# Pairing the attention's score and value matmuls on TensorE's queue

## The chip, the cores and the metric

The kernel runs on the eight cores of one Trainium2 chip. Each core computes 128 of the 1024 tokens, with a halo of 64 earlier ones, and reads every weight for itself; the cores exchange nothing. The metric is the device time in microseconds (us) of the slowest core.

## The reference, cut to what matters

One layer of pooling mixer with its MLP, then one layer of windowed attention with its MLP, all in float32:

```
kv = rms_norm(h, norm_kv_g) @ w_kv + b_kv          # one shared K/V, 4 groups of 64
q  = hn @ w_q + b_q                                # 16 heads of 64, 4 per K/V group
s  = q . k over a band of 2 chunks of 64 keys, * 64**-0.5, + rel_bias, masked
m  = max(max(s), sink);  p = exp(s - m);  p = p / (sum(p) + exp(sink - m))
h  = h + (p @ v) @ w_o + b_o
h  = h + (relu(hn2 @ w_up)**2) @ w_down            # 1024 -> 4096 -> 1024
out = rms_norm(h, norm_f_g)
```

## The kernel before

**Weights.** All large weights come as one stream of 148 pieces of 128x1024 float32 (512 KB), two pieces per transfer, into a ring of 10 raw slots (L284 to L289). The kernel multiplies at float32 accuracy with operands split in two halves: for each piece ScalarE (ACT) rounds a high half (`split_hi`, L344) and VectorE (DVE) subtracts it to get the low half (`split_lo`, L943), into a ring of 9 split slots. `split_hi` of a piece waits until TensorE (PE) has multiplied with the piece nine before it (semaphore `multiplied`); SyncE (SP) issues a transfer only when `split_lo` has finished with both raw slots that it overwrites (`w_lo`, L287). In order the pieces are: up and down weights of layer 0, keys, queries, values (V, 2 pieces), output projection (O, 8 pieces, one for each `output_chunk`), up (UP1, 32) and down (DOWN1, 32) of layer 1.

**Order.** Every engine runs a list written out by hand, strictly in that order, and waits on semaphores. The attention's lists are at L797 to L845 (PE), L490 to L517 (ACT) and L1112 to L1131 (DVE).

**Attention.** The work is in four half groups, a = 0..3, with i = a // 2 (which 8 heads) and n = a % 2 (which 64 queries). For each one:

- `scores(a)` on PE (L737): four matmuls of keys by queries, on 64 of the array's rows each (L751), into PSUM banks 4 and 5 (a even) or 0 and 1 (a odd);
- `logits(a)` on DVE: scale and bias out of PSUM (L1088, L1091), and the row maximum (L1094);
- `exponentials(a)` on ACT (L469), four rows of work with their sums;
- `softmax(a)` on DVE: reciprocal and product (L1099, L1101);
- `transpose_probs(a)` on PE (L763), all into bank 6, then `copy_probsT(a)` on ACT (L477) into one of two buffers;
- `weighted_values(a)` on PE (L777), on 64 of the array's columns each, which waits for `copy_probsT(a)` (`pT_copied`);
- `output_high(a)` on ACT (L486), which waits for `weighted_values(a)` (`pv_full`), and `output_low(a)` on DVE (L1107), which give the operand of the output projection. `output_chunk(0)` to `(3)` need a = 0 and 1, `output_chunk(4)` to `(7)` all four.

Around them stand `transpose_queries` (L734), the three-pass matmuls of the value chunks (`value_chunk(n, c)`, L691 to L693), and `transpose_stream(0)`, `(1)` (L787), the transposes of the residual, which wait for the last `logits` because they take banks 0 and 1.

The part of ACT's list that matters behind `exponentials(3)` reads: `split_hi(O + 6)`, `output_high(2)`, `split_hi(O + 7)`, `copy_stream(0)`, `copy_probsT(3)`, `split_hi(UP1)`, `output_high(3)`, `copy_stream(1)`, then five more `split_hi`. DVE's reads: `softmax(3)`, `split_lo(O + 6)`, `output_low(2)`, `split_lo(O + 7)`, `output_low(3)`, then `split_lo` of UP1, UP1 + 1 and UP1 + 2.

After the attention PE does `output_chunk(4)` to `(7)`, transposes the new residual (`transpose_h3`, L852) for the second MLP, and runs UP1 (L892 to L897) and DOWN1 (L691 to L693).

Of the kernel before, what the change touches and what calls it, by code (L numbers as in the profile page):

```python
# [31 lines left out]
DC = D // P  # L32
# [87 lines left out]
def trunk(nc, x_tok, bands_in_ap, cols_in, pool_w_in, weights, b_v, norm_f_g, rel_bias,  # L120
          one_hot_in, ident_in, out):
    ctx = ExitStack()
    with ctx:
# [3 lines left out]
        def sem(name):  # L127
            return ctx.enter_context(nc.semaphore(name))
# [88 lines left out]
        def score_banks(a):  # L217
            return (4, 0)[a % 2]
# [4 lines left out]
        def sqT_bank(b):  # L223
# [12 lines left out]
        multiplied = sem("multiplied")  # L236
# [16 lines left out]
        k_copied, k_summed, k_scaled, k_out, v_full, v_out = (  # L253
            sem(n) for n in ("k_copied", "k_summed", "k_scaled", "k_out", "v_full", "v_out"))
# [320 lines left out]
        def _(pe):  # L575
# [112 lines left out]
            def three_passes(dst, x_hi, x_lo, p, w, start, stop):  # L688

                pe.wait_ge(w_lo, p + 1)  # L690
                pe.matmul(dst, x_hi, split[:, p % SPLIT, 0, w], start=start, stop=False)  # L691
                pe.matmul(dst, x_lo, split[:, p % SPLIT, 0, w], start=False, stop=False)  # L692
                return pe.matmul(dst, x_hi, split[:, p % SPLIT, 1, w], start=False, stop=stop)  # L693

            def query_chunk(half, c):

                pe.wait_ge(kvq_lo, c + 1)
                return three_passes(Q_OUT[half], q_acts[:, c, 0:TOK], q_acts[:, c, TOK:2 * TOK],
                                    (Q0, Q1)[half] + c // 2, slice(c % 2 * HB, (c % 2 + 1) * HB), c == 0,
                                    c == DC - 1)  # L700

            def value_chunk(n, c):

                return three_passes(bank[VALUES + n][:, 0:KV_D], acts[:, c, CHUNK * n:CHUNK * n + P],
                                    acts[:, c, L0 + CHUNK * n:L0 + CHUNK * n + P], V + c // 4,
                                    slice(c % 4 * KV_D, (c % 4 + 1) * KV_D), c == 0, c == DC - 1)
# [23 lines left out]
            def transpose_queries(half):  # L730
                pe.wait_ge(q_out[half], 1)
                for g in range(GROUP):
                    tile = GROUP * half + g
                    mm = pe.transpose(Q_T[half][:, g * P:(g + 1) * P], q[:, tile * P:(tile + 1) * P], ident[:, :])  # L734
                mm.then_inc(qT_full, 1)

            def scores(a):  # L737

                i, n = a // 2, a % 2
                first_bank = score_banks(a)  # L740
                if a == 0:
                    pe.wait_ge(k_out, 2)
                if a == 1:
                    pe.wait_ge(k_scaled, 1)
                pe.wait_ge(qT_out, i + 1)
                if a >= 2:
                    pe.wait_ge(logits_done, a - 1)
                for s in range(2):
                    rows = slice(HEAD_DIM * s, HEAD_DIM * (s + 1))
                    for pr in range(2):  # L750
                        mm = pe.matmul(bank[first_bank + s][:, pr * BAND:(pr + 1) * BAND],  # L751
                                       qT[rows, i, n, 2 * pr:2 * pr + 2, :].rearrange("p g t -> p (g t)"),
                                       kT[rows, i, CHUNK * n:CHUNK * n + BAND], start=True, stop=True)
                mm.then_inc(scores_full, 1)

            def transpose_probs(a):
                pe.wait_ge(probs_done, a + 1)
                if a == 0:
                    pe.wait_ge(qT_out, 2)
                else:  # L760
                    pe.wait_ge(pT_copied, a)
                for s in range(4):
                    mm = pe.transpose(PROBS_T[:, s * P:(s + 1) * P], probs[:, a, s, 0:BAND], ident[:, :])  # L763
                mm.then_inc(pT_full, 1)

            def weighted_values(a):
                i, n = a // 2, a % 2
                pe.wait_ge(pT_copied, a + 1)
                if a < 2:
                    pe.wait_ge(v_out, a + 1)  # L770
                if a == 0:
                    pe.wait_ge(q_out[1], 1)
                elif a >= 2:
                    pe.wait_ge(logits_done, 3)
                for s in range(2):
                    k = 2 * i + s
                    mm = pe.matmul(PV[a][HEAD_DIM * s:HEAD_DIM * (s + 1), 0:256],  # L777
                                   v[:, n, k * HEAD_DIM:(k + 1) * HEAD_DIM],
                                   probsT[:, a % 2, s * 256:(s + 1) * 256], start=True, stop=True)
                mm.then_inc(pv_full, 1)  # L780

            def transpose_stream(e):

                pe.wait_ge(h2_biased, DC)
                pe.wait_ge(logits_done, 4)
                for d in range(4 * e, 4 * e + 4):
                    mm = pe.transpose(bank[H_T + e][:, (d % 4) * P:(d % 4 + 1) * P], hT[:, d, HALO:L0],  # L787
                                      ident[:, :])
                mm.then_inc(hT_full, 1)

            def output_chunk(c, halves=(0, 1)):
                for e in halves:
                    mm = three_passes(bank[O_OUT + e], o_acts[:, c, 0:TOK], o_acts[:, c, TOK:2 * TOK], O + c,
                                      slice(e * HB, (e + 1) * HB), c == 0, c == DC - 1)
                return mm
# [14 lines left out]
            query_chunk(1, 6)  # L810
            query_chunk(1, 7).then_inc(multiplied, 1)
            scores(0)
            transpose_queries(1)
            scores(1)
            pe.wait_ge(down_summed, DC)
            value_chunk(0, 0)
            value_chunk(0, 1)
            scores(2)
            for c in range(2, 5):
                value_chunk(0, c)  # L820
            scores(3)
            for c in range(5, DC):
                mm = value_chunk(0, c)
            mm.then_inc(v_full, 1)
            transpose_probs(0)
# [4 lines left out]
            for c in range(4, DC):  # L830
                mm = value_chunk(1, c)
            mm.then_inc(multiplied, 1)
            weighted_values(0)
            transpose_stream(0)
            weighted_values(1)
            transpose_probs(2)
            transpose_stream(1)
            pe.wait_ge(o_lo, 2)
            output_chunk(0).then_inc(multiplied, 1)
            weighted_values(2)  # L840
            output_chunk(1).then_inc(multiplied, 1)
            transpose_probs(3)
            output_chunk(2).then_inc(multiplied, 1)
            weighted_values(3)
            output_chunk(3).then_inc(multiplied, 1)  # L845

# [30 lines left out]
            for b in range(8):  # L877
# [3 lines left out]
                for m in range(4):  # L881
# [6 lines left out]
                    for cc in range(2):  # L888
                        c = 2 * m + cc
# [5 lines left out]
                    for cc in range(2):  # L895
                        c = 2 * m + cc
# [380 lines left out]
```

## Time and profile before

| | us |
|---|---|
| two timed runs | 318.84 and 339.9 (median 329.37) |
| profiled execution | 318.88 |
| its span, slowest core (core 1) | 317.1 |
| spans of the eight cores | 315.3 to 317.1 |
| PE busy | 306.1 (97%) |
| DVE busy | 250.7 (79%) |
| ACT busy | 219.2 (69%) |
| DMA | 82.84 MB, mean 261 GB/s |

The profiled execution spends 318.88 us in all, of which 317.1 us lie between the first and the last instruction of the slowest core. Busy shares are averages over the whole kernel; the attention takes only the stretch from about 189 to 209 us.

### The profile page before, as it was taken

To read this page: it belongs to the slowest core of one execution; us is meant where nothing else is said; L and a number is where in the kernel's file an instruction comes from. 1 tells how busy PE (TensorE), PEld (TensorE's weight loads), DVE (VectorE), ACT (ScalarE), POOL (GpSimd) and SP (SyncE) were. 2 spreads that over 40 slices of the span, in tenths; PEclk is the share of its full clock that TensorE was granted. 3 is DMA by queue.
4 is the path that set the end of the run, shared out by engine and by line. 5 is a ranking of instruction groups with operands and counts; after the bars stand their busy time and mean duration, and the time that the engine had idled before them with its cause. 6 is when DMAs were issued, how large, how long until landed. Compare 5 with 4: busy or idle time off the path is not lost.

```text
span 317.1 us, 4978 instructions; the slowest of 8 cores (315.3 to 317.1 us)
## 1 busy us (share of the span) xinstructions
PE 306.1 (97%) x1896; PEld 280.9 (89%) x1896; DVE 250.7 (79%) x341; ACT 219.2 (69%) x347; POOL 8.3 (3%) x23
## 2 busy tenths in 40 slices
PE   5899999999999999999999999999999999999992
PEld 3899999999999999999999878778888878999962
DVE  0169899999999767786766789788998878787774
ACT  3455877876667565667556588787999989667552
POOL 3000000101000000000002000000000000000000
PEclk9999999999999999999999999999999999999997
DMA  6995979799999987566655976087899999999901
GB/s 181 315 345 197 327 246 291 251 251 291 309 360 308 254 266 261 198 221 248 239 206 221 236 259 252 10 270 252 277 307 336 315 348 345 338 344 342 338 27 66
DMA packets 12519, 82.84 MB, mean 261 GB/s; under 512 B 1584, under 2 KB 2080, under 8 KB 2896
## 3 DMA queue, kind: packets, MB, share of 16 engines
q1 hardware_dynamic: 11888, 80.54, 75.7%
q0 software_dynamic: 608, 1.99, 3.5%
q8 instruction: 15, 0.25, 0.3%
q14 instruction: 8, 0.07, 0.1%
HBM read 81.21 MB, written 1.31 MB: 260 GB/s over the span
## 4 chain that ended last, share of the span: by engine, by line
PE 53%; issue 41%; DMA 2%; DVE 1%; ACT 0%; SPq 0%; POOL 0%; POOLq 0%; DVEq 0%
PE banks L621 28%; PE banks L628 18%; DMA x<-in_x_tok 2%; PE banks L600 2%; PE banks L612 1%; PE banks L683 1%; DVE acts L962 1%; PE banks L691 1%; PE banks L692 1%; PE banks L693 1%; PE banks L589 1%; PE banks L684 0%; DVE hT L968 0%; POOL rstd L327 0%; ACT h L570 0%
## 5 line engine op out<-in xcount | busy, mean ns | idle before, releaser
L943 DVE TENSOR_TENSOR split<-raw,split 128x1024 fp32r<-128x1024 f32 x148 | 176.8, 1221 | 33.1 <-ACT split L344 32.5
L344 ACT ACTIVATE split<-raw 128x1024 fp32r<-128x1024 f32 x148 | 151.4, 1052 | 42.2 <-PE banks L628 27.1
L621 PE MATMUL banks<-acts,split 128*128 128x384 f32 x256 | 50.7, 340 | 0.3 <-DVE acts L962 0.3
L621 PE MATMUL banks<-sq,split 128*128 128x384 f32 x256 | 50.9, 341 | 0.0
L621 PEld LDWEIGHTS banks<-acts,split 128*128 128x128 f32 x256 | 43.5, 189 | 1.0 <-DVE acts L962 0.6
L621 PEld LDWEIGHTS banks<-sq,split 128*128 128x128 f32 x256 | 43.5, 189 | 0.0
L628 PEld LDWEIGHTS banks<-sq,split 128*128 128x128 f32 x256 | 33.1, 191 | 0.0
L628 PE MATMUL banks<-sq,split 128*128 128x192 f32 x256 | 33.1, 272 | 0.0
L628 PEld LDWEIGHTS banks<-acts,split 128*128 128x128 f32 x256 | 32.6, 191 | 0.0
L628 PE MATMUL banks<-acts,split 128*128 128x192 f32 x256 | 32.6, 271 | 0.0
L691 PE MATMUL banks<-split,sq 128*128 128x256 f32 (+1 forms) x96 | 31.0, 323 | 0.6 <-DVE split L943 0.5
L693 PE MATMUL banks<-split,sq 128*128 128x256 f32 (+1 forms) x96 | 30.7, 320 | 0.0
L692 PE MATMUL banks<-split,sq 128*128 128x256 f32 (+1 forms) x96 | 30.6, 318 | 0.0
L892 PE MATMUL banks<-split,acts 128*128 128x512 f32 x64 | 25.8, 403 | 0.0
L893 PE MATMUL banks<-split,acts 128*128 128x512 f32 x64 | 25.0, 391 | 0.0
L691 PEld LDWEIGHTS banks<-split,sq 128*128 128x128 f32 x96 | 18.1, 188 | 3.4 <-DVE split L943 1.9
L897 PE MATMUL banks<-split,acts 128*128 128x512 f32 x64 | 19.7, 390 | 0.0
L692 PEld LDWEIGHTS banks<-split,sq 128*128 128x128 f32 x96 | 18.1, 189 | 1.4
L693 PEld LDWEIGHTS banks<-split,sq 128*128 128x128 f32 x96 | 18.0, 188 | 1.4
L394 ACT ACTIVATE sq<-tmp_s 128x384 fp32r<-128x384 f32 x16 | 8.4, 527 | 13.8 <-DVE tmp_s L997 13.8
L897 PEld LDWEIGHTS banks<-split,acts 128*128 128x128 f32 x64 | 12.0, 188 | 2.7
L892 PEld LDWEIGHTS banks<-split,acts 128*128 128x128 f32 x64 | 12.0, 188 | 2.3
(143 smaller groups left out, 347.1 us busy)
## 6 DMA issues: line engine op xcount, KB each, us to landing
raw<-in_weights SPq DMA_DIRECT2D x74, 1024.0 KB, 8.1
pool_w<-in_pool_w SPq DMA_DIRECT2D x1, 1024.0 KB, 10.0
x<-in_x_tok SPq DMA_DIRECT2D x2, 448.0 KB, 5.4
diag_dram<-diag POOLq DMA_DIRECT2D x1, 768.0 KB, 12.5
bias<-diag_dram POOLq DMA_DIRECT2D x2, 256.0 KB, 13.0
gf_row<-in_norm_f_g POOLq DMA_DIRECT2D x1, 512.0 KB, 9.8
bands<-in_bands SPq DMA_DIRECT2D x2, 168.0 KB, 7.2
out_y<-h SPq DMA_DIRECT2D x1, 320.0 KB, 2.3
```

The source lines that it names most:

```text
L344: act.activation(split[:, p % SPLIT, 0, :], raw[:, p % RAW, :], ACT.Copy).then_inc(w_hi, 1)
L394: act.activation(sq0[:, f:f + 2, 0:L0], tmp_s[:, pair % 2, 0:2 * L0].rearrange("p (a n) -> p a n", a=2), ACT.Copy).then_inc(up_hi, 1)
L600: mm = pe.matmul(banks[:, DIFF + g, (c % 2) * L0 + t * OUT_T:(c % 2) * L0 + (t + 1) * OUT_T], x[:, t, c * P:(c + 1) * P], bands_r[:, t, g ...
L621: pe.matmul(dst[:, 0:2 * L0], hi[:, c, :], moving[:, c, :], start=first and c == 0, stop=False)
L628: mm = pe.matmul(dst[:, 0:L0], lo[:, c, :], moving[:, c, 0:L0], start=False, stop=last and c == 7)
L691: pe.matmul(dst, x_hi, split[:, p % SPLIT, 0, w], start=start, stop=False)
L692: pe.matmul(dst, x_lo, split[:, p % SPLIT, 0, w], start=False, stop=False)
L693: return pe.matmul(dst, x_hi, split[:, p % SPLIT, 1, w], start=False, stop=stop)
L892: pe.matmul(dst, acts1[:, c, 0:TOK], hi[:, cc, :], start=c == 0, stop=False)
L893: pe.matmul(dst, acts1[:, c, TOK:2 * TOK], hi[:, cc, :], start=False, stop=False)
L897: mm = pe.matmul(dst, acts1[:, c, 0:TOK], lo[:, cc, :], start=False, stop=c == DC - 1)
L943: dve.tensor_tensor(split[:, p % SPLIT, 1, :], raw[:, p % RAW, :], split[:, p % SPLIT, 0, :].bitcast(F32), ALU.subtract).then_inc(w_lo, 1)
```

## The change

Only PE's list changes, with one wait. `scores(1)` now directly follows `scores(0)`, ahead of `transpose_queries(1)`; its own wait for `k_scaled` is dropped (the wait of `scores(0)` for `k_out` comes after that event). `scores(2)` and `scores(3)` follow each other behind six value chunks, where two and five stood ahead of them. `transpose_stream(0)` moves ahead of `weighted_values(0)`, which `weighted_values(1)` then follows directly; `transpose_stream(1)` moves ahead of `transpose_probs(2)`. `transpose_probs(3)` moves from behind `output_chunk(1)` to ahead of it, and `weighted_values(2)` moves from ahead of `output_chunk(1)` to behind `output_chunk(2)`, next to `weighted_values(3)`. ACT's, DVE's, SP's and GpSimd's lists are as before.

```diff
@@ -740,8 +740,6 @@
                 if a == 0:
                     pe.wait_ge(k_out, 2)
-                if a == 1:
-                    pe.wait_ge(k_scaled, 1)
                 pe.wait_ge(qT_out, i + 1)
@@ -810,16 +808,14 @@
             scores(0)
+            scores(1)
             transpose_queries(1)
-            scores(1)
             pe.wait_ge(down_summed, DC)
-            value_chunk(0, 0)
-            value_chunk(0, 1)
+            for c in range(6):
+                value_chunk(0, c)
             scores(2)
-            for c in range(2, 5):
-                value_chunk(0, c)
             scores(3)
-            for c in range(5, DC):
+            for c in range(6, DC):
                 mm = value_chunk(0, c)
             mm.then_inc(v_full, 1)
             transpose_probs(0)
@@ -830,17 +826,17 @@
             mm.then_inc(multiplied, 1)
+            transpose_stream(0)
             weighted_values(0)
-            transpose_stream(0)
             weighted_values(1)
+            transpose_stream(1)
             transpose_probs(2)
-            transpose_stream(1)
             pe.wait_ge(o_lo, 2)
             output_chunk(0).then_inc(multiplied, 1)
+            transpose_probs(3)
+            output_chunk(1).then_inc(multiplied, 1)
+            output_chunk(2).then_inc(multiplied, 1)
             weighted_values(2)
-            output_chunk(1).then_inc(multiplied, 1)
-            transpose_probs(3)
-            output_chunk(2).then_inc(multiplied, 1)
             weighted_values(3)
             output_chunk(3).then_inc(multiplied, 1)
```

## Rows read from the trace of the kernel before

**Rows 1.** Stretches, core 1: busy us by engine, PE clock, DMA share, GB/s.

```profile
221.20:224.00 2.80, 2.80 (x14) 2.29 (x14) 2.80 (x3) 2.77 (x5) 0.00 (x0) 1.00 0.25 59
264.00:284.00 20.00, 20.00 (x131) 18.06 (x130) 16.30 (x16) 14.63 (x17) 0.00 (x0) 1.00 1.01 339
```

**Rows 2.** Waits from 213 us on: total us, times, longest.

```profile
ACT split L344 <- DMA raw<-in_weights: 13.4, 15, 1.4
PEld banks L691 <- DVE split L943: 1.9, 3, 0.8
```

**Rows 3.** Timeline by 221 us: start, us, engine, line, operation.

```profile
217.81 0.60 PE L852 MATMUL banks<-ident,h 128*128 128x128 f32 x4
219.93 2.35 DVE L943 TENSOR_TENSOR split<-raw,split 128x1024 fp32r<-128x1024 f32 x2
221.17 0.33 SPq L288 DMA_DIRECT2D raw<-in_weights  x1
```

**Rows 4.** Timeline of the scores, 189 to 193 us, PE and its loads.

```profile
189.28 0.72 PE L751 MATMUL banks<-kT,qT 64*128 64x128 f32 x8
...
190.19 0.66 PE L734 MATMUL banks<-ident,q 128*128 128x128 f32 x4 [0.19 <-ACT q L495]
...
190.78 0.53 PEld L751 LDWEIGHTS banks<-kT,qT 64*128 64x128 f32 x8 [0.17 <-issue]
...
191.43 0.39 PE L691 MATMUL banks<-split,acts 128*128 128x256 f32 x1
...
192.33 0.72 PE L751 MATMUL banks<-kT,qT 64*128 64x128 f32 x8
```

**Rows 5.** Timeline: logits(2), the last logits, values, the first output chunk.

```profile
196.04 0.28 DVE L1088 SCALAR_TENSOR_TENSOR probs<-banks,bias_first 128x128 f32<-128x128 f32 x1
...
198.73 0.69 DVE L1094 TENSOR_REDUCE neg_max<-probs 128x4 f32<-128x516 f32 x1
...
199.91 0.65 PE L777 MATMUL banks<-probsT,v 128*64 128x256 f32 x4
...
202.68 0.50 PE L691 MATMUL banks<-split,o_acts 128*128 128x512 f32 x1
```

**Rows 6.** Timeline of the second half groups, 204 to 211 us.

```profile
204.27 0.65 PE L777 MATMUL banks<-probsT,v 128*64 128x256 f32 x4
...
204.74 0.69 DVE L1101 TENSOR_TENSOR probs<-probs,inv_denom 128x512 f32<-128x512 f32 x1
...
205.35 0.36 ACT L486 ACTIVATE o_acts<-banks 128x256 fp32r<-128x256 f32 x1
...
206.36 0.60 PE L763 MATMUL banks<-ident,probs 128*128 128x128 f32 x4
...
207.03 0.59 ACT L477 ACTIVATE probsT<-banks 128x512 f32<-128x512 f32 x1
...
208.29 0.65 PE L777 MATMUL banks<-probsT,v 128*64 128x256 f32 x4
208.87 0.50 PE L691 MATMUL banks<-split,o_acts 128*128 128x512 f32 x1
208.99 0.38 ACT L486 ACTIVATE o_acts<-banks 128x256 fp32r<-128x256 f32 x1 [0.41 <-PE banks L777]
...
209.40 0.43 DVE L1107 TENSOR_TENSOR o_acts<-banks,o_acts 128x256 fp32r<-128x256 f32 x1 [1.24 <-ACT o_acts L486]
...
210.38 0.40 PE L691 MATMUL banks<-split,o_acts 128*128 128x512 f32 x1
```

**Rows 7.** Timeline of PE's first idle stretches, core 4.

```profile
8.65 0.99 PE L589 MATMUL banks<-ident,x 112*128 112x112 f32 x8 [2.39 <-DMA x<-in_x_tok]
```

**Rows 8.** The same, core 1.

```profile
8.79 1.75 PE L589 MATMUL banks<-ident,x 112*128 112x112 f32 x8 [2.29 <-DMA x<-in_x_tok]
```

**Rows 9.** The 11 us behind it, columns as in rows 1: core 4, then core 1.

```profile
9.00:20.00 11.00, 10.67 (x50) 10.49 (x49) 3.00 (x8) 4.22 (x11) 0.74 (x2) 0.53 0.99 326
9.00:20.00 11.00, 11.00 (x49) 11.00 (x49) 2.75 (x8) 4.35 (x11) 0.74 (x2) 1.00 1.00 331
```

## The prediction

> **What bounds the kernel now.** I read the stretches first, to see which resource is full where. From 264 to 284 us the DMA engines are busy for the whole time at 339 GB/s, and so is PE; from 221.2 to 224 us the DMA share is 0.25 [rows 1]. The waits say who is short: behind 213 us ACT's rounding of weight pieces waits 13.4 us in total for transfers, while PE waits only three times for a split piece, 1.9 us together [rows 2]. So the second MLP runs at the pace of the weight stream, with PE just as fast. The timeline around 221 us shows what starts that stream: PE transposes the last residual columns at 217.81, DVE makes the operands out of them and then the low half of piece UP1 + 5 at 219.93, and SP issues the next transfer when that is done, at 221.17 [rows 3]. The DMA engines were nearly empty by then [rows 1] and stay full afterwards. Whatever moves PE before 217.81 thus moves both the stream and PE's own work by the same amount, and so the end. The attention is where PE's order sets the time.
>
> **The change part by part.** The profiled execution took 318.88 us, 317.1 us of it span. Its time is that of the lower of the two timed runs (318.84); the median of 329.37 lies halfway to the other one, so I sum against 318.88.
>
> *Scores 0 and 1.* Before, `scores(0)` starts at 189.28, the queries' transposes wait for ACT's `q` until 190.19, `scores(1)` starts at 190.78 and its eight loads take 0.53, with 0.17 idle before and 0.65 from its start to the next block's [rows 4]. After, `scores(1)` fits at 189.81, the transposes start at 189.81 + 0.65 = 190.46, 0.27 later, and the value chunks at about 191.0, 0.4 earlier. PE gains the 0.17 + 0.12 of one change of array shape and fills the wait. ACT copies the transposed queries up to 0.2 later. The dropped wait costs nothing either way: `k_out` is later than `k_scaled`.
>
> *Scores 2 and 3.* Two value chunks took 0.90 (191.43 to 192.33) [rows 4], so six take at most 2.7, and `scores(2)` starts by 193.8, `scores(3)` by 194.4. DVE reads them only from 196.04 on [rows 5], since it is still at its own list. Later scores are covered by that; without the cover each would delay the softmax by its 1 to 1.5 us. PE gains another 0.2 to 0.3, so that it finishes the value chunks near 199.15 instead of 199.9.
>
> *Stream before values.* `transpose_stream(0)` now comes first and waits for the last `logits`, which end at 198.73 + 0.69 = 199.42, on DVE's path. PE starts it at about 199.5, `weighted_values(0)` at 200.1 and `(1)` at 200.65. Before, all four blocks between 199.91 and 202.68 took 2.77 [rows 5]; they now end near 202.1, but `output_chunk(0)` needs DVE's `output_low(1)`. I take 202.3, a gain of 0.4.
>
> *Probs 3 ahead of output chunk 1.* This is the first new wait. `softmax(3)` ends at 204.74 + 0.69 = 205.43 [rows 6]; its chain (the transposes of probs 2, ACT's copy and exponentials) starts within 0.1 of before. `output_chunk(0)` with its lead-out took 204.27 - 202.68 = 1.59, so PE is free at 203.9 and stands until 205.5: 1.6 us, with both output chunks queued behind the waiting transposes. Before, `weighted_values(2)` and `output_chunk(1)` covered this.
>
> *Values 2 and 3 together.* This is the second new wait and the larger. Transposes and one output chunk took 208.29 - 206.36 = 1.93, another chunk takes 1.51 (208.87 to 210.38) less the change of shape [rows 6], so `weighted_values(2)` starts at 205.5 + 1.93 + 1.45 = 208.9, where it started at 204.27. `weighted_values(3)` behind it waits for `copy_probsT(3)`. That copy stands in ACT's list behind `output_high(2)`, which waits for `weighted_values(2)`. ACT cannot pass it: from the values' start to `output_high` are 208.99 - 208.29 = 0.70, and from `output_high(2)` through `split_hi(O + 7)` and `copy_stream(0)` to the end of `copy_probsT(3)` are 207.03 + 0.59 - 205.35 = 2.27 [rows 6]. So `weighted_values(3)` starts at 208.9 + 0.70 + 2.27 + 0.05 = 211.9 instead of 208.29. PE stands for 2.4 us of it. The queues behind: on ACT `split_hi(O + 7)`, on DVE `output_low(2)` and the low halves of O + 7 and UP1, and on SP three transfers that wait for these low halves. All of them move by about 4 us, in a stretch whose DMA engines have room [rows 1].
>
> *What is late next.* `output_chunk(3)` starts 0.58 after the values, at 212.5, and ends at 214.0. `output_chunk(4)` then needs `output_low(3)`: ACT gets to `output_high(3)` behind `split_hi(UP1)`, about 1.05 after the copy, near 212.95, and DVE is done 209.40 + 0.43 - 208.99 = 0.84 later, at 213.8 [rows 6]. It just misses being a wait. `output_chunk(4)` thus starts at 214.0 to 214.1 instead of 210.38, 3.7 later. DVE's three low halves of UP1 now start behind 213.8 instead of at 209.8, so the first half of the residual may be 4.2 to 4.4 late instead of 3.7.
>
> *Sum.* The two stalls cost 1.6 + 2.4 = 4.0, and what came before gains 0.4, with 0.1 for one change of shape less: 3.6 to 3.7. Carried to the transposes at 217.81 and the transfer of 221.17 [rows 3], it moves the end to 318.88 + 3.7 = **322.6 us**, 1.2% slower. Bounds: if the stream of weights were not delayed with PE, PE would absorb its 1.9 [rows 2], which leaves +1.8; with DVE's later halves it is +4.4. With some 0.3% between executions that gives 320 to 324.5 for this case alone.
>
> **The rivals.**
>
> *A, the clock falls* (slower by over 2%). On core 4 PE idled 2.39 us in the opening [rows 7] and its granted clock was then 0.53 over the next 11 us, which is the 1.2 GHz level for most of it, and took 11 x 0.47 = 5.2 us from its matmuls. Core 1 idled 2.29 us [rows 8] and stayed at 1.00 [rows 9]. The second stall is as long as these, and a shorter one stands 3.5 us before it, in work that is otherwise dense, which speaks against. If one core drops there, its output chunks and the first up chunks run at half pace before the transfer of 221.17: 3 to 5.2 more, 325.6 to 327.8 us. It decides from the point where the stall ends, near 212, and the slowest core counts. I give it 0.17. The Trainium skill, "TensorE: Matmul & The Clock Gate", section "Why this matters for your kernels", says that idle gaps between bursts of matmuls send the clock back to its lower level, which speaks against this change; core 1's opening shows that a gap of this size need not.
>
> *B, the saved shape changes reach the end* (not slower). Each pairing joins two blocks and saves about 0.29 [rows 4]; four pairings and the filled wait of 0.26 are 1.4, and the time is 317.5 us. It would need the two stalls to be absent, so that `copy_probsT(3)` did not come behind `output_high(2)`. The lists say that it does. 0.05. By the Trainium skill, "TensorEngine Tiling (Array Packing)", section "Key Properties", changing the tiling mode drains the engine; the 0.17 and 0.12 around the scores fit such a drain, and this alone would make the change a gain.
>
> *C, the stalls are absorbed* (no change). If the stream's start at 221.17 were early enough for the MLP, the 1.9 us of PE's waits and a faster stream could take in most of the 3.7: 319 to 320 us. Against it stands the stream that is full to the end [rows 1] and ACT's waits for it [rows 2]. 0.10.
>
> **How the numbers follow.** Forecast 0.68, A 0.17, B 0.05, C 0.10. Two percent, about what a measurement of this kernel tells from no change, are 6.4 us: below 312.5 and above 325.3. Nothing here comes near the lower bound but an error of kind: 0.02. Above the upper one lies A, and a tail of the forecast in which a further wait follows: 0.20 together. Within 2%: 0.78. The range takes in the forecast, A and nearly all of C, and leaves out B: 318.5 to 328.
>
> **What would show it.** PE has an idle stretch of about 1.6 us in front of the last L763 block, released by DVE's L1101, and one of about 2.4 us between the last two L777 blocks, released by ACT's L477, 3 us apart in their starts; `output_chunk(0)` starts 0.3 to 0.5 earlier; the transposes of 217.81 and the transfer of 221.17 come 3.5 to 4.4 later; the stretches behind have PE clock 1.00 and the same DMA share. A core with a clock under 1.00 behind 212 us would show A. The prediction is wrong if PE doesn't stand between the two L777 blocks, or if the transfer of 221.17 keeps its time.

## The result and the profile after

The comparable runs of the changed kernel take 1.0172 times those of before (95% interval 1.0139 to 1.0205), which is 5.5 us on 318.9; the profiled execution took 324.94 us against 318.88. The median of all eleven timed runs, 333.93 us against 319.5, stands outside my range, since in eight of them some cores ran at a granted clock of 0.84 to 0.93 over the whole run; the ratio leaves such runs out, and where nearly all runs of a comparison, those of before included, were of this kind (experiments 1 to 8), the medians only stand side by side and the traces decide. The forecast was 322.6 us, 3.7 more than before. It was wrong: 3.7 is what the cores lost whose clock stayed up, and most cores lost another 1.5.

Two rows from the list of cores of the changed kernel:

```profile
core 3: 319.6 us, clock 0.995
core 4: 323.1 us, clock 0.992
```

**The stalls.** PE's waits on core 4 of the changed kernel between 195 and 218 us; before, it had none there:

```profile
PE banks L775 <- ACT probsT L477: 2.4, 1, 2.4
PE banks L761 <- DVE probs L1097: 1.6, 1, 1.6
PE banks L785 <- DVE neg_max L1090: 0.6, 1, 0.6
```

(Lines behind 743 are two to four lower than before: L761 is the transposes of probs, L775 the weighted values, L785 the stream, L848 the residual's transposes.) Core 4's timeline shows the first wait and each link of the second, larger one:

```profile
205.93 0.66 PE L761 MATMUL banks<-ident,probs 128*128 128x128 f32 x4 [1.57 <-DVE probs L1097]
...
209.32 0.65 PE L775 MATMUL banks<-probsT,v 128*64 128x256 f32 x4
210.02 0.38 ACT L486 ACTIVATE o_acts<-banks 128x256 fp32r<-128x256 f32 x1 [4.14 <-PE banks L775]
210.31 1.05 ACT L344 ACTIVATE split<-raw 128x1024 fp32r<-128x1024 f32 x1
...
211.25 0.59 ACT L481 ACTIVATE h<-banks 128x512 f32<-128x512 f32 x1
...
211.73 0.60 ACT L477 ACTIVATE probsT<-banks 128x512 f32<-128x512 f32 x1
...
212.38 1.12 PE L775 MATMUL banks<-probsT,v 128*64 128x256 f32 x4 [2.40 <-ACT probsT L477]
...
223.39 0.60 PE L848 MATMUL banks<-ident,h 128*128 128x128 f32 x4
...
226.75 0.33 SPq L288 DMA_DIRECT2D raw<-in_weights  x1
```

Read it downward: values 2 at 209.32, `output_high(2)` 0.70 later (ACT had stood for 4.14 us with everything behind it), a split, the copy of the stream, the copy of probs 3, and only then values 3, 3.06 us behind values 2. The last row but one answers to 217.81 and the last to 221.17 in [rows 3].

**The clock.** The block of values 3 takes 1.12 us here where it took 0.65 in [rows 6]. Core 4's stretches (columns as in [rows 1]) say why:

```profile
210.00:212.40 2.40, 0.02 (x2) 0.02 (x2) 1.44 (x2) 2.38 (x5) 0.00 (x0) 0.97 0.00 0
212.40:216.00 3.60, 3.60 (x11) 2.34 (x12) 2.25 (x4) 3.33 (x5) 0.00 (x0) 0.54 0.22 66
216.00:221.00 5.00, 5.00 (x25) 4.08 (x24) 3.62 (x4) 3.55 (x6) 0.00 (x0) 1.00 0.82 298
```

PE did nothing for 2.4 us, and then ran at a granted 0.54, nearly all of it the 1.2 GHz level, before it was back at 2.4 GHz. On core 6 the clock fell a little later, so that values 3 still took 0.65 us; the loss was the same. Its two stretches (TensorE alone: us, PE busy, PE clock, DMA share, GB/s):

```profile
210.30:212.40 2.10, 2.04 (x9) 0.90 0.37 59
212.40:214.50 2.10, 2.10 (x6) 0.50 0.93 394
```

Core 3 stood just as long as core 4 and kept its clock:

```profile
211.09 0.65 PE L775 MATMUL banks<-probsT,v 128*64 128x256 f32 x4 [2.40 <-ACT probsT L477]
...
220.62 0.60 PE L848 MATMUL banks<-ident,h 128*128 128x128 f32 x4
...
223.99 0.33 SPq L288 DMA_DIRECT2D raw<-in_weights  x1
```

To compare cores that started the attention at different times, I count from the first transposes of the queries (L734) to the last transposes of the residual. The starts are, for core 1 before and for cores 4 and 3 of the changed kernel:

```profile
187.36 0.60 PE L734 MATMUL banks<-ident,q 128*128 128x128 f32 x4
...
187.70 0.60 PE L734 MATMUL banks<-ident,q 128*128 128x128 f32 x4
...
186.41 0.60 PE L734 MATMUL banks<-ident,q 128*128 128x128 f32 x4
```

Before, that is 217.81 - 187.36 = 30.45 us on core 1, and within 0.02 of it on all eight cores. In the changed kernel it is 34.2 on cores 0, 1 and 3 (+3.75) and 35.7 on cores 2, 4, 5, 6 and 7 (+5.25). I call this **the distance** below. Counted from the same start, SP's transfer of 221.17 comes 3.8 and 5.2 to 5.3 later.

### The profile page after: what moved, and what is told of

Same layout as the page of the kernel before. It is cut to its first block, busy times and chain, and to the rows that moved or that the text cites. A ratio compares the mean times of both kernels' runs of the same rounds, so it can differ in the third digit from the quotient of the medians.

```text
span 323.1 us, 4977 instructions; the slowest of 8 cores (319.6 to 323.1 us)
## 1 busy us (share of the span) xinstructions
PE 307.3 (95%) x1896; PEld 282.1 (87%) x1896; DVE 250.5 (78%) x341; ACT 218.9 (68%) x347; POOL 8.3 (3%) x23
## 4 chain that ended last, share of the span: by engine, by line
PE 52%; issue 42%; DMA 2%; DVE 1%; ACT 0%; SPq 0%; POOL 0%; POOLq 0%
PE banks L621 28%; PE banks L628 17%; DMA x<-in_x_tok 2%; PE banks L600 2%; PE banks L612 1%; PE banks L683 1%; DVE acts L958 1%; PE banks L691 1%; PE banks L692 1%; PE banks L693 1%; PE banks L589 1%; PE banks L684 0%; DVE hT L964 0%; POOL rstd L327 0%; ACT h L570 0%
## 5 line engine op out<-in xcount | busy, mean ns | idle before, releaser
L692 PE MATMUL banks<-split,sq 128*128 128x256 f32 (+1 forms) x96 | 30.6, 318 | 0.0
```

## The experiments

**1. Only the first half groups changed.** The scores, the stream's transposes and values 0 and 1 as changed; from output chunk 0 on the order of before.

```diff
             output_chunk(0).then_inc(multiplied, 1)
-            transpose_probs(3)
-            output_chunk(1).then_inc(multiplied, 1)
-            output_chunk(2).then_inc(multiplied, 1)
             weighted_values(2)
+            output_chunk(1).then_inc(multiplied, 1)
+            transpose_probs(3)
+            output_chunk(2).then_inc(multiplied, 1)
             weighted_values(3)
```

> The scores are paired and the first two weighted values are paired as in the changed kernel, but the order from output chunk 0 on is that of before (weighted values 2 ahead of output chunk 1, transposes of probs 3 ahead of output chunk 2). Theory S (the loss is all in the second half groups): PE has no idle stretch over 0.7 us between 202 and 214 us on any core, the clock stays at 1.00 there, and the time is 0.3 to 0.5 us under before, ratio 0.998 to 1.000. Rival P (pairing itself or the later scores cost something): 1 us or more over before. Rival G (the saved changes of array shape all reach the end): 1.4 us under before, ratio 0.995.

Medians 330.72 against 331.3 us. The distance is 30.12 on cores 0 to 3, 0.33 less (30.6 on cores 4 to 7, whose granted clock fell to 0.81 before its end). Core 0's timeline has one wait, the stream's for the last logits:

```profile
199.48 0.63 PE L785 MATMUL banks<-ident,hT 128*128 128x128 f32 x4 [0.65 <-DVE neg_max L1090]
200.03 1.08 PE L775 MATMUL banks<-probsT,v 128*64 128x256 f32 x8
...
217.20 0.60 PE L848 MATMUL banks<-ident,h 128*128 128x128 f32 x4
```

The pairing costs nothing and brings 0.3 us. That the stream's wait of 0.65 us for DVE's logits keeps it from bringing more is my reading; no run takes that wait away.

**2. Only the second half groups changed**, in the kernel before: the reverse of that diff.

> Before, with only the order from output chunk 0 on taken from the change: transposes of probs 3 ahead of output chunk 1, weighted values 2 and 3 next to each other behind output chunk 2. Theory S: both stalls are here, about 1.2 to 1.6 us in front of the transposes and 2.4 us between the two last blocks of values, and the whole of the changed kernel's loss: 4 us from the stalls and up to 1.7 more where a core's granted clock falls behind the second one, 323 to 325 us, ratio 1.012 to 1.020. Rival P: a part of the loss stays with the other edits, ratio under 1.010.

Medians 335.9 against 331.3 us (ratio 1.014). PE's idle rows on core 1:

```profile
204.71 0.66 PE L763 MATMUL banks<-ident,probs 128*128 128x128 f32 x4 [1.15 <-DVE probs L1101]
211.16 1.12 PE L777 MATMUL banks<-probsT,v 128*64 128x256 f32 x4 [2.40 <-ACT probsT L477]
```

The distance is 34.1 on two cores, 35.6 on five and 36.9 on this one: 34.1 is within 0.1 of the changed kernel's 34.2, so the whole loss is here. Without the earlier edits the first stall is 1.15 and not 1.57: arriving 0.4 us earlier only lengthened it.

**3. The second stall filled.** In the changed kernel:

```diff
+            def keep_busy(count):
+                moving = q_acts[:, :, :].rearrange("p c n -> p (c n)")[:, 0:HB]
+                for _ in range(count):
+                    pe.matmul(bank[7], q_acts[:, 0, 0:TOK], moving, start=True, stop=True)
...
             weighted_values(2)
+            keep_busy(10)
             weighted_values(3)
```

> The changed kernel with ten matmuls of 512 columns, whose result nobody reads, put between weighted values 2 and 3, where PE stood 2.4 us. They take about 10 x 0.23 = 2.3 us and end when ACT's copy of probs 3 ends. Theory K (the excess over my 3.7 us is the granted clock that falls in this idle stretch): the clock stays at 1.00 on all cores behind 209 us, the values 3 start at the same distance behind values 2 (about 3.06 us) and the cores end 3.7 to 4.2 us later than before: 322.6 to 323.2 us, ratio 1.012 to 1.013, 1.3 to 1.7 us under the changed kernel. Rival L (the excess is the weight stream or the longer DVE queue): the same as the changed kernel, ratio 1.017.

Medians 334.85 against 331.3 us (1.011); the distance is 34.2 on cores 1 to 4. Run once more, with before at a median of 318.92 us:

> The changed kernel with the ten unread matmuls in the second stall once more, for a time beside undisturbed runs of before: 34.2 us from the queries' to the last residual transposes on every core, clock 1.00 behind the stall, ratio 1.011 to 1.013 (theory K). Rival L: 1.017 as in the changed kernel.

The ratio is 1.0117 (1.0088 to 1.0145), and the distance 34.2 on all eight cores. Core 0's timeline, and its stretch behind:

```profile
208.99 0.65 PE L775 MATMUL banks<-probsT,v 128*64 128x256 f32 x4
209.57 2.56 PE L798 MATMUL banks<-q_acts 128*128 128x512 f32 x10
212.06 0.65 PE L775 MATMUL banks<-probsT,v 128*64 128x256 f32 x4
...
212.00:217.00 5.00, 5.00 (x24) 3.73 (x24) 4.03 (x5) 5.00 (x7) 0.00 (x0) 1.00 0.57 200
```

Values 3 start 3.07 us behind values 2, as in the changed kernel, and end in 0.65. More work on PE, and the ratio is lower by 0.0055 (1.75 us). The two intervals just overlap, but the four comparable executions here, 322.06 to 323.14 us, all lie under the changed kernel's four, 323.95 to 325.62 (before: medians of 318.92 and 319.5). With no core at 35.7 any more, the excess over 3.7 us was the clock, and theory K holds.

**4. ACT's copy moved ahead**, in the changed kernel:

```diff
             split_hi(O + 6)
+            copy_probsT(3)
             output_high(2)
             split_hi(O + 7)
             copy_stream(0)
-            copy_probsT(3)
             split_hi(UP1)
             output_high(3)
```

> The changed kernel with one line of ACT's list moved: the copy of probs 3 stands ahead of output_high(2), where it doesn't wait for weighted values 2. Theory S: the second stall of 2.4 us goes and so does the fall of the clock behind it; the first stall of 1.6 us stays; 318.9 + 1.6 - 0.4 = 320.1 us, ratio 1.003 to 1.005. Rival L (the late values 2 themselves cost, through output_low and the low halves queued behind it on DVE): over 321.5 us, ratio over 1.008.

Medians 332.7 against 331.3 us (1.004), which looks like theory S; the trace does not. The distance is 33.41, +3.0 where I expected +1.2. Core 0's timeline:

```profile
210.13 0.39 ACT L486 ACTIVATE o_acts<-banks 128x256 fp32r<-128x256 f32 x1 [2.80 <-PE banks L775]
...
212.78 0.38 ACT L486 ACTIVATE o_acts<-banks 128x256 fp32r<-128x256 f32 x1
...
213.20 0.42 DVE L1103 TENSOR_TENSOR o_acts<-banks,o_acts 128x256 fp32r<-128x256 f32 x1 [0.48 <-ACT o_acts L486]
...
213.68 0.50 PE L691 MATMUL banks<-split,o_acts 128*128 128x512 f32 x1 [1.57 <-DVE o_acts L1103]
```

`output_high(3)` came 2.65 us behind `output_high(2)`, behind two splits and a copy, and output chunk 4 waited 1.57 us for it. The stall had moved one step down. That the medians show less than half of the distance I can't explain, and I rest nothing on them; experiment 9 is the cleaner one.

**5. The changed kernel once more.**

> The changed kernel itself once more, as the reference beside the next ones. From the first transposes of the queries to the last transposes of the new residual, PE takes 30.45 us before and 34.2 us (clock kept) or 35.7 us (clock fallen behind the second stall) in the changed kernel. Theory K (whether a core's clock falls depends on where the idle stretch lies in time, not on the core): again some cores at 34.2 and some at 35.7, not the same ones. Rival M (it is a property of a core or chip): the same cores, or all or none of them. Ratio 1.015 to 1.019.

Medians 338.06 against 333.33 us (1.014). The distance is 34.2 on cores 0 and 1, 35.7 on cores 2 and 3, and 34.3 to 34.5 on cores 4 to 7, where the granted clock fell to 0.81 near its end. In the first profile cores 0, 1 and 3 had kept the clock: core 3 now lost it, and cores 4 to 7, all of which had lost it, kept it. The chip may have been another one, but experiment 7 ran on the same chip as this and has the same stall of 2.40 us: there core 3 kept its clock again, and cores 0, 1, 4, 6 and 7 lost it. So it is no fixed property of a core; what decides it these runs don't show. Core 3's stretch (columns as for core 6 above):

```profile
212.00:217.00 5.00, 3.54 (x10) 0.66 0.38 105
```

**6. A delay alone.** The kernel before with `keep_busy(10)` ahead of `output_chunk(3)`.

> The kernel before with ten matmuls of 512 columns, whose result nobody reads, ahead of output chunk 3. PE never stands, the clock has no cause to fall, and everything behind is about 10 x 0.23 = 2.3 us late. Theory T (what delays PE ahead of the transposes of the new residual delays the weight stream too, so it passes to the end in full): +2.2 to +2.4 us, ratio 1.0070 to 1.0075. Rival C (the stream or PE's slack in the second MLP takes part of it in): +0.4 us or so, ratio under 1.003.

Medians 336.02 against 333.33 us, +2.7. Core 1's timeline:

```profile
208.45 2.57 PE L800 MATMUL banks<-q_acts 128*128 128x512 f32 x10
...
219.71 0.60 PE L858 MATMUL banks<-ident,h 128*128 128x128 f32 x4
```

The distance is 32.75, +2.3, so by the medians nothing in the second MLP took the delay in. The ratios of experiments 3 and 9 say it more firmly: +3.77 in the distance came out as 1.0117, which is 3.7 us, and +1.13 as 1.0039, which is 1.2. Rival C falls.

**7. The first stall taken away.** The changed kernel with `transpose_probs(3)` behind `output_chunk(1)`, values 2 and 3 still together behind `output_chunk(2)`.

> The changed kernel with the transposes of probs 3 back behind output chunk 1; the weighted values 2 and 3 stay together behind output chunk 2. Theory S (two separate stalls): the first shrinks from 1.57 us to about 0.1, the second stays at 2.4 us, and from the queries' to the last residual transposes it is 32.6 us (+2.2 on before) with the clock kept, 34.1 with it fallen; ratio 1.007 to 1.012. Rival D (removing the first stall only lengthens the second): 34.2 us as in the changed kernel, ratio 1.017.

Medians 336.09 against 333.33 us (1.008). Beside the stream's 0.6, the waits are 0.2 and 2.4 us. The distance is 32.8 on the two cores that kept the clock (+2.4), 34.3 on four and 35.6 on two, which lost 1.5 and 2.8 more. One stretch each of cores 2 and 3:

```profile
213.00:217.00 4.00, 4.00 (x11) 0.50 0.35 117
213.00:217.00 4.00, 4.00 (x19) 1.00 0.70 262
```

The two stalls are separate and add, and the clock falls behind the 2.4 us stall without the first one ahead of it.

**8. Both lists made to follow.** As 7, with ACT and DVE changed too:

```diff
             split_hi(O + 6)
-            output_high(2)
             split_hi(O + 7)
             copy_stream(0)
             copy_probsT(3)
             split_hi(UP1)
+            output_high(2)
             output_high(3)
...
             split_lo(O + 6)
-            output_low(2)
             split_lo(O + 7)
+            output_low(2)
             output_low(3)
```

> The changed kernel with the transposes of probs 3 behind output chunk 1, and with ACT's and DVE's lists made to follow: ACT does split_hi(O + 7), copy_stream(0), copy_probsT(3) and split_hi(UP1) ahead of output_high(2) and (3), DVE does split_lo(O + 7) ahead of output_low(2). Theory S: no idle stretch of PE over 0.7 us, clock 1.00, 30.0 us from the queries' to the last residual transposes (before 30.45), time 0.4 to 0.6 us under before, ratio 0.998 to 0.999: the pairing is worth this and no more. Rival G: 1.4 us under before, ratio 0.9955.

Medians 332.98 against 333.33 us. Run once more, with before at a median of 318.92 us:

> The changed kernel with the transposes of probs 3 behind output chunk 1 and with ACT's and DVE's lists following, once more beside undisturbed runs of before: 30.2 us instead of 30.45, ratio 0.998 to 1.000, a difference that lies within the spread (theory S). Rival G: 0.9955.

The ratio is 1.001 (0.999 to 1.003), the distance 30.2 against 30.45. PE's waits on core 4:

```profile
PE banks L785 <- DVE neg_max L1090: 0.6, 1, 0.6
PE banks L761 <- DVE probs L1097: 0.2, 1, 0.2
```

With every list following, the order costs nothing and gains nothing that can be measured. No version here beats the kernel before.

**9. PE's list as changed, the others following.** The changed kernel with `copy_probsT(3)` first, then `split_hi(O + 7)`, `copy_stream(0)`, `split_hi(UP1)` and the two `output_high`; DVE as in 8.

> The changed kernel's PE list untouched, with ACT's and DVE's lists following it: ACT does copy_probsT(3), split_hi(O + 7), copy_stream(0) and split_hi(UP1) ahead of output_high(2) and (3), DVE does split_lo(O + 7) ahead of output_low(2). Theory Q (the 1.6 us in front of output chunk 4, which showed when only the copy was moved, is output_high(3) queued behind two splits and a copy on ACT): it goes too, only the first stall of 1.6 us is left, the granted clock stays at 1.00 and from the queries' to the last residual transposes it is 31.6 us (before 30.45, with the copy alone moved 33.41), ratio 1.003 to 1.005. Rival R (output_low(3) is late for another reason, such as DVE's own queue): 33 us or more.

The ratio is 1.0039 (1.0016 to 1.0063) and the distance 31.58 on all eight cores. Core 1 waits 0.6 us for the last logits, as in experiment 8, and once more:

```profile
PE banks L761 <- DVE probs L1097: 1.6, 1, 1.6
```

Theory Q holds: the wait of experiment 4 was `output_high(3)` in ACT's queue. What is left is the first stall, and no core's clock falls behind it: the granted clock is 1.00 there on all eight.

**10. The second stall half filled**, with `keep_busy(5)`.

> The changed kernel with five matmuls, whose result nobody reads, between weighted values 2 and 3, so that about 1.2 us of the idle stretch of 2.4 us are filled. The start of weighted values 3 is the same, since ACT's copy sets it. Theory K (the clock falls where PE stands for most of 2.4 us, and not after 1.6 us, as the first stall never made it fall): 1.00 behind it on all cores that run at 1.00 before, 34.2 us from the queries' to the last residual transposes, ratio 1.011 to 1.013. Rival N (the low activity as a whole between 204 and 212 us does it, whatever is filled): some cores still fall, to 35.7 us.

There were too few comparable runs for a ratio (two, 322.57 and 323.0 us); the trace decides. Core 3's waits, then its stretches:

```profile
PE banks L761 <- DVE probs L1103: 1.6, 1, 1.6
PE banks L775 <- ACT probsT L477: 1.0, 1, 1.0
...
208.00:212.00 4.00, 3.35 (x16) 1.84 (x14) 1.02 (x2) 1.96 (x4) 0.00 (x0) 1.00 0.02 6
212.00:217.00 5.00, 4.60 (x21) 3.50 (x22) 4.03 (x5) 5.00 (x8) 0.00 (x0) 1.00 0.53 172
```

The distance is 34.2 on all eight cores: 1.0 us of idling behind the filler costs the stall and no clock. Rival N falls.

## Why the prediction was wrong, point by point

- **What bounds the kernel**: held. Experiments 3, 6 and 9 passed their delays to the end in full, and SP's transfer moved with PE on every core.
- **Scores and stream**: the gain by output chunk 0 was predicted as 0.4 and is 0.33 in experiment 1. The wait of the stream for the last logits was predicted in its place and measured 0.6.
- **Probs 3 ahead of output chunk 1**: predicted 1.6 us, measured 1.57, released by DVE's softmax.
- **Values 2 and 3 together**: predicted 2.4 us, measured 2.40, released by ACT's copy. Values 3 were put 0.70 + 2.27 + 0.05 = 3.02 behind values 2 and came 3.06 behind.
- **The sum**: +3.7 predicted, +3.75 measured in the distance on the cores that kept their clock. The later half of the residual that I feared for the upper bound did not show.
- **The clock**: this is the step that failed. I kept it out of the sum and made it rival A with a chance of 0.17, because one core in the opening had kept its clock through 2.29 us [rows 8, 9] and because the work around the stall was dense. Dense work did not protect it: five of eight cores lost it and 1.5 us with it. The slowest core counts, so a chance for one core had to be turned into a chance for any of eight. The two cores that I compared also made it look as if the length of an idle stretch decided. It does not decide alone. In the same profile of before, core 0's clock fell after 1.72 us and a further 0.65 (first two rows), and in experiment 9 core 6 kept its clock through 3.73 (last two):

```profile
5.96 0.99 PE L589 MATMUL banks<-ident,x 112*128 112x112 f32 x8 [1.72 <-DMA ident<-in_ident]
9.00:20.00 11.00, 11.00 (x53) 11.00 (x52) 3.66 (x10) 4.28 (x11) 0.55 (x2) 0.60 1.00 331
...
9.94 1.75 PE L589 MATMUL banks<-ident,x 112*128 112x112 f32 x8 [3.73 <-DMA x<-in_x_tok]
9.00:20.00 11.00, 10.06 (x46) 10.06 (x47) 2.38 (x7) 4.13 (x10) 0.74 (x2) 1.00 1.00 327
```

  The size of the term was wrong as well, the other way: I priced it at 3 to 5.2 us, the upper figure from the opening [rows 9], and it took 1.5, or 2.8 on one core in experiment 2 and on two in experiment 7. Why the lower level lasted longer in the opening is open; it was not for want of work, as PE was busy there for 10.67 of 11 us [rows 9]. By the Trainium skill, "TensorE: Matmul & The Clock Gate", section "Why this matters for your kernels", idle gaps between bursts of matmuls send the clock back to its lower level; the gaps that it warns of are somewhat longer than this one. The trace shows the drop on five of eight cores already at 2.40 us, and three cores kept the clock through the same stretch.
- **The other rivals**: B and C fall. Both stalls are there, and nothing was absorbed.
- **The size and the range**: 3.7 + 1.5 is 5.2 and the measured 1.7% is 5.5 us. That lies in my range; the median of all timed runs, 333.93 us, does not, and the range had no room for it; whether the change has a part in that stays open.

## What to carry to other kernels

When blocks are paired on one engine, follow each partner's operand back through the other engines' lists: here values 3 needed a copy that stood behind work that waited for values 2, so pairing them on PE alone put PE, ACT, DVE and the weight queue in series. Move all the lists together or none. And price an idle stretch of TensorE with the clock behind it, over all cores: the slowest one is the kernel's time.

## What the runs showed of the hardware

Four profiles have an idle stretch of 2.40 us in otherwise dense work (the changed kernel and experiments 2, 5 and 7). Behind it the granted clock fell on 19 of their 32 cores, on 2 to 6 of the eight at a time and not on the same ones. It cost 1.5 us on 16 of them and 2.8 on three. Directly behind the stretch of 1.6 us it fell on no core of the seven profiles that have it. That is no rule for other places: in the opening, one core lost the clock after 1.72 and 0.65 us and another kept it through 3.73. With ten or five matmuls, whose result nobody reads, put into the 2.4 us, it fell to the 1.2 GHz level on none of 24 cores in three profiles, and ten of them brought the ratio from 1.0172 to 1.0117. Pairing the scores and the first two blocks of values gained 0.33 us in all.
